# Products of ones in TensorE's waits, 192-column last chunks, and one token block turned first, in a two-block transformer kernel

## The diff under test

PE gets `keep_warm(bank, n)`: n fp32 products of a 128x128 and a 128x256 piece of `ones` into the bank that its next products overwrite. In all 326 of them stand ahead of waits. In `turn_block` the wait for the bank now stands ahead of the wait for the rows, and the ones between the two. In a network, PE turns only token block 0 first, starts `gate_up(0)` on it, and turns block 1 after half of its 24 products. The last chunk of the four networks of the first block gets 2 x 192 columns. On DVE, `layer_norm` calls `x_lo(0)` ahead of the last two instructions of block 1, ACT interleaves to suit, and one slab behind the network of the second block is split earlier. At the start one DMA is issued later and one earlier.

```diff
+            def by_tokens2(bank, x, k, b, w, first, width, start, stop):
+                h, l = (t[:, first:first + 512].rearrange("p (s f) -> p s f", s=2)[:, :, 0:width] for t in w)
+                out = bank.rearrange("p (s f) -> p s f", s=2)[:, :, 0:width]
...
+            def keep_warm(bank, n):
+                for _ in range(n):
+                    mm(bank[:, 0:T], ones[:, 0:P], ones[:, 0:T], True, True)
+
+            def turn_block(src, b, warm=0):
                 for dh in range(2):
+                    bank = unit("dve", "x2_ready")
+                    if dh == 0:
+                        keep_warm(bank, warm)
                     pe.wait_ge(S["u_ready"], c.next("u_ready"))
-                    bank = unit("dve", "x2_ready")
...
+            def ffn(src, chunks, warm, last=WIDE):
+                turn_tokens(src, 1, (warm[0],))
                 def gate_up(k):
                     w = [slab(), None]
                     for b in range(2):
                         bank = unit("act", "h_mul")
+                        if k == 0 and b == 0:
+                            keep_warm(bank, warm[1])
                         for i in range(KT):
                             if k == 0 and i % 4 == 0:
                                 pe.wait_ge(S["x2_ready"], c.next("x2_ready"))
                             if b == 0 and i == 4:
+                                if k == 0:
+                                    turn_block(src, 1)
                                 w[1] = slab()
...
+            def small_weights(bank, warm):
+                keep_warm(bank, warm)
                 pe.wait_ge(S["sw_ready"], c.next("sw_ready"))
...
             def layer1(l):
-                turn_tokens(u3)
-                ffn(CHUNKS)
-                turn_tokens(u3)
-                small_weights(unit("dve", "dve_free"))
+                ffn(u3, CHUNKS, (0, 3) if l else (0, 20), LAST)
+                turn_tokens(u3, 2, (8, 18))
+                small_weights(unit("dve", "dve_free"), 7)
...
-                turn_tokens(u3)
-                ffn(CHUNKS)
+                ffn(u3, CHUNKS, (2, 3), LAST)
...
-                    turn_block(u3, b)
+                    turn_block(u3, b, (14, 6)[b])
...
-                small_weights(unit("dve", "dve_free"))
+                small_weights(unit("dve", "dve_free"), 6 if l else 20)
...
                 if l == LAYERS - 1:
+                    turn_tokens(ht3, 2, (20, 20))
                     route()
                     moe()
                 else:
-                    ffn(CHUNKS)
-                    turn_tokens(ht3)
+                    ffn(ht3, CHUNKS, (20, 3))
+                    turn_tokens(ht3, 2, (8, 20))
...
+                bank = unit("dve", "top_logits")
+                keep_warm(bank, 4)
                 pe.wait_ge(S["logits_out"], c.next("logits_out"))
...
+                bank = unit("dve", "dve_free")
+                keep_warm(bank, 14)
                 pe.wait_ge(S["sel_ready"], c.next("sel_ready"))
...
+                            keep_warm(bank, 18 if i == 0 else 0)
                             pe.wait_ge(S["x2_ready"], c.next("x2_ready", 2 * BLOCKS[i]))
...
+            keep_warm(dveb[:, 0, :], 24)
-            turn_tokens(ht3)
+            turn_tokens(ht3, 2, (2, 8))
             if layers2:
                 pe.wait_ge(S["tab_in"], 16)
...
             def layer_norm(turned=True):
+                    if b and turned:
+                        x_lo(0)
                     dve.wait_ge(S["dev_ready"], c.next("dev_ready"))
...
+                    if b == 0:
+                        ahead(c.get("slab") + 1)
                 if turned:
-                    x_lo(0)
                     x_lo(1)
```

More of the change, by code:

```diff
@@ L28 @@
 CHUNKS = 11
+LAST = 2752 - (CHUNKS - 1) * WIDE
 M_HEADS = 4
@@ L605, in turn_block, with turn_tokens @@
                     m.then_inc(S["t_full"], 1)
-            def turn_tokens(src):
+            def turn_tokens(src, blocks=2, warm=(0, 0)):
                 c.align()
[L609 to L613, removed]
+                for b in range(blocks):
+                    turn_block(src, b, warm[b])
+            def ffn(src, chunks, warm, last=WIDE):
+                turn_tokens(src, 1, (warm[0],))
                 def gate_up(k):
@@ L622, in gate_up @@
                             if b == 0 and i == 4:
+                                if k == 0:
+                                    turn_block(src, 1)
                                 w[1] = slab()
-                            m = by_tokens(bank, x2v, i, b, w[i // 4], i % 4 * 512, 512, i == 0, i == KT - 1)
+                            if k == chunks - 1 and last < WIDE:
+                                m = by_tokens2(bank, x2v, i, b, w[i // 4], i % 4 * 512, last, i == 0, i == KT - 1)
+                            else:
+                                m = by_tokens(bank, x2v, i, b, w[i // 4], i % 4 * 512, 512, i == 0, i == KT - 1)
                             if b == 1 and i == 3:
@@ L1297, in stdbuf, with ffn @@
                 return std[:, (k % 2) * 512:(k % 2 + 1) * 512]
-            def ffn(chunks, scaled, beside=None):
+            def ffn(chunks, scaled, beside=None, last=WIDE):
                 c.align()
@@ L1318, in ffn @@
                             o = (k % 2) * 512 + b * T
-                            go(SIL[c.block][:, o:o + T], actb[:, b, 0:T], ACT.Silu,
+                            w = last if k == chunks - 1 else WIDE
+                            go(SIL[c.block][:, o:o + w], actb[:, b, 0:w], ACT.Silu,
                                scale=rinv_t[:, b:b + 1] if scaled else 1.0).then_inc(S["sil_ready"], c.one("sil_ready"))
@@ L1431, in layer1 @@
                     x_hi(b)
+                    if b == 0 and l == 0:
+                        ahead(1)
                 roots(0, 2)
-                ffn(CHUNKS, True, lambda k: split_small() if k == 5 else None)
+                if l == 0:
+                    load_gain()
+                    load_small(0)
+                ffn(CHUNKS, True, lambda k: split_small() if k == 5 else None, last=LAST)
                 c.align()
@@ L1665, in layer1 @@
                     load_gain()
-                ffn(CHUNKS, True, lambda k: split_small() if k == 5 and l == LAYERS - 1 else None)
+                ffn(CHUNKS, True, lambda k: split_small() if k == 5 and l == LAYERS - 1 else None, last=LAST)
                 c.align()
@@ L1851, in layer2 @@
                 c.align()
+                ahead(c.get("slab") + 1)
                 deviations()
-                x_hi(0)
-                x_hi(1)
                 if l == LAYERS - 1:
@@ L1971, in rms_late @@
                            ALU.mult).then_inc(S["u_ready"], c.one("u_ready"))
+                    if into is None:
+                        if b:
+                            x_lo(0)
+                            ahead(c.get("slab") + 1)
+                            x_lo(1)
+                        continue
+                    if b == 0 and early:
+                        ahead(c.get("slab") + 1)
                     x_lo(b)
@@ L2017, in layer_norm, with ffn @@
                             ALU.mult, ALU.add).then_inc(S["u_ready"], c.one("u_ready"))
+                    if b == 0:
+                        ahead(c.get("slab") + 1)
                 if turned:
-                    x_lo(0)
                     x_lo(1)
-            def ffn(chunks, up_scale, beside=None):
+            def ffn(chunks, up_scale, beside=None, last=WIDE):
                 c.align()
@@ L2031, in ffn @@
                             o = (k % 2) * 512 + b * T
-                            STT(HF[c.block][:, o:o + T], actb[:, b, T:2 * T], up_scale(k, b), SIL[c.block][:, o:o + T],
+                            w = last if k == chunks - 1 else WIDE
+                            STT(HF[c.block][:, o:o + w], actb[:, b, T:T + w], up_scale(k, b), SIL[c.block][:, o:o + w],
                                 ALU.mult, ALU.mult).then_inc(S["h_mul"], c.one("h_mul"))
```

45 lines of the change are left out of this document (25 added, 20 removed).

## The program it belongs to

```python
h = h + 0.5 * swiglu(rmsnorm(h, ffn1_norm), ffn1_w_gate, ffn1_w_up, ffn1_w_down)   # 1024 -> 2752 -> 1024
u = rmsnorm(h, mix_norm)
z = u @ w_in                       # mLSTM heads, sliding-window attention, gates
h = h + merged @ w_out
h = h + 0.5 * swiglu(rmsnorm(h, ffn2_norm), ffn2_w_gate, ffn2_w_up, ffn2_w_down)
h = h + jax.nn.sigmoid(rmsnorm(h, ple_norm) @ ple_gate_w) * (p_i @ ple_proj_w)
```

```python
x = layer_norm(DN_ALPHA * x + token_mixer(x, ...), ln1_g, ln1_b)
f = swiglu_2(x, ...) if layer == 0 else moe_swiglu(x, ...)     # 1024 -> 2816 -> 1024; 8 experts, top 2
x = layer_norm(DN_ALPHA * x + f, ln2_g, ln2_b)
```

## The kernel as it stood

| | |
|---|---|
| median of 3 runs | 3251.95 us |
| time of the profiled execution | 3254.55 us |
| its span, first to last instruction | 3252.8 us |
| PE busy | 3054.0 us (94%) |
| DVE, ACT busy | 1965.0 us (60%), 1622.3 us (50%) |
| mean granted clock of PE | 0.971 |
| DMA | 601.23 MB, mean 185 GB/s |

### Its profile

One profiled execution on the slowest core, in us unless ns is written; L12 is line 12 of the kernel. 1 busy time (PEld: TensorE's weight loads), 2 busy tenths in 40 slices (PEclk: granted clock), 3 DMA queues, 4 the chain that ended last, 5 costly groups with the idle time before them and its releaser, 6 DMA issues.

```text
span 3252.8 us, 41152 instructions
## 1 busy us (share of the span) xinstructions
PE 3054.0 (94%) x16748; PEld 2631.4 (81%) x16748; DVE 1965.0 (60%) x2080; ACT 1622.3 (50%) x1748; POOL 33.0 (1%) x32
## 2 busy tenths in 40 slices
PE   6989999999989999998889978979999999999997
PEld 5879998877879998877877868868878888888886
DVE  4546665455546666554665456564585467548888
ACT  4446654444446664445434445333464356446775
POOL 0000000000000000000100001000000000000000
PEclk9999999999999999998999989989999999999999
DMA  5534344544534344553234532154685567557995
GB/s 203 189 124 169 143 169 175 184 181 151 192 131 165 137 170 167 194 181 127 78 111 170 182 129 78 52 196 179 218 303 218 183 255 296 193 183 287 366 349 214
DMA packets 84848, 601.23 MB, mean 185 GB/s; under 512 B 9408, under 2 KB 10176, under 8 KB 13120
## 3 DMA queue, kind: packets, MB, share of 16 engines
q1 hardware_dynamic: 80928, 586.75, 49.3%
q10 hardware_dynamic: 3744, 11.95, 1.0%
HBM read 597.61 MB, written 1.05 MB: 184 GB/s over the span
## 4 chain that ended last, share of the span: by engine, by line
PE 88%; DVE 7%; ACT 3%; issue 1%; DMA 1%; ACTq 0%; DVEq 0%; SPq 0%
PE actb L517 50%; PE acc L517 23%; PE dveb L517 12%; DVE wl L1898 2%; ACT wh L1237 2%; PE dveb L603 1%; PE dveb L635 1%; PE dveb L678 1%; DVE x L1943 0%; DVE ht L1957 0%; PE acc L797 0%; DVE mix_r L2121 0%; DVE ht L2016 0%; DMA gain<-rows_w 0%; DVE U L2463 0%
## 5 line engine op out<-in xcount | busy, mean ns | idle before, releaser
L1898 DVE TENSOR_TENSOR wl<-raw,wh 128x2048 fp32r<-128x2048 f32 x407 | 932.7, 2293 | 641.8 <-ACT wh L1237 639.1
L517 PE MATMUL actb<-wh,x 128*128 128x512 f32 (+1 forms) x3888 | 1114.2, 368 | 11.3 <-DVE wl L1898 11.3
L1237 ACT ACTIVATE wh<-raw 128x2048 fp32r<-128x2048 f32 x407 | 777.8, 1913 | 526.8 <-PE acc L517 280.5
L517 PEld LDWEIGHTS actb<-wh,x 128*128 128x128 f32 x3888 | 708.1, 190 | 133.5 <-DVE wl L1898 11.9
L517 PE MATMUL actb<-wl,x 128*128 128x512 f32 (+1 forms) x1944 | 712.6, 367 | 0.0
L517 PE MATMUL acc<-wh,x2m 128*128 128x512 f32 x2104 | 687.4, 397 | 10.4 <-DVE mix_r L2121 5.5
L517 PEld LDWEIGHTS acc<-wh,x2m 128*128 128x128 f32 x2104 | 395.2, 188 | 92.1 <-issue 6.6
L1898 DVE TENSOR_TENSOR wl<-mix,wh 128x2048 fp32r<-128x2048 f32 x150 | 343.8, 2292 | 175.8 <-ACT wh L1237 172.6
L517 PEld LDWEIGHTS actb<-wl,x 128*128 128x128 f32 x1944 | 369.5, 190 | 58.8
L517 PE MATMUL acc<-wl,x2m 128*128 128x512 f32 x1052 | 410.2, 390 | 0.0
L1237 ACT ACTIVATE wh<-mix 128x2048 fp32r<-128x2048 f32 x150 | 287.5, 1917 | 176.3 <-PE acc L517 90.8
(11 more groups left out here) (371 smaller groups left out, 2820.1 us busy)
## 6 DMA issues: line engine op xcount, KB each, us to landing
raw<-stream SPq DMA_DIRECT2D x293, 1024.0 KB, 4.8
mix<-experts SPq DMA_DIRECT2D x150, 1024.0 KB, 4.8
raw<-experts SPq DMA_DIRECT2D x114, 1024.0 KB, 4.8
gain<-rows_w ACTq DMA_DIRECT2D x16, 512.0 KB, 4.2
mix<-const ACTq DMA_DIRECT2D x1, 1216.0 KB, 5.2
ht<-x_t SPq DMA_DIRECT2D x1, 1024.0 KB, 4.8
mix<-gmlp_w ACTq DMA_DIRECT2D x2, 512.0 KB, 5.9
out<-ht SPq DMA_DIRECT2D x2, 512.0 KB, 2.7
```

The source lines that it names most:

```text
L517: return pe.matmul(out, lhs, rhs, start=start, stop=stop, skip_group_check=True)
L1237: go(wh[:, d * SLAB:(d + 1) * SLAB], raw_at(m), ACT.Copy).then_inc(S["hi_done"], c.one("hi_done"))
L1898: TT(wl[:, d:d + SLAB], raw_at(m), asf(wh[:, d:d + SLAB]), ALU.subtract).then_inc(S["lo_done"], c.one("lo_done"))
```

## Forecast, written ahead of the run

PE was taken to bound the kernel, with 88% of the chain, and idle waits lower its clock. Terms -10.2 - 18.3 - 2 + 14.2 + 11.3 + 3 + 22 + 1 = +21 on 3252 gave 3273; range 3250 to 3302.

## On the chip

Run time went up by 1.1%.

The changed kernel takes 3287.34 us (median of 4 runs, 3286.67 to 3289.2), the kernel before 3251.99 (4 runs of the same comparison): ratio 1.011, 95% interval 1.0092 to 1.0127. It is 35 us slower; 21 were forecast, and 3287 lies inside the range of 3250 to 3302.

A forecast was written before the change was run, and what follows sets the result against it.

The forecast's parts named there:

- the third rival: Late waits leave the clock low, so ones at mixers and first expert cost 0.86 each: 23 us more, 3296; chance 0.14.
- The first rival: A product of ones is one pass, 0.12 us, so 180 late ones cost 56 us less: 3217; chance 0.12.
- The second: Late stages give back a third to a half of 47.5 us (mixers, second block's start, last layer): 3249 to 3257; chance 0.08.
- PE's busy time: Sign in the profile after: it should rise by about 326 x 0.43 = 140 us, with mean clock above 0.971.
- Last chunks: Four times 48 products of 384 columns in place of 512 save 2.56 us each, together -10.2.
- Network starts: Four starts of the first block's networks: block 0's products wait for block 0 alone, -4.9, -4.9, -4.0 and -4.5, sum -18.3.
- the first per-layer gate: 14 and 6 ones fill idle time at the gate, so products run faster: -1 us a layer, sum -2.
- Mixers: First-block mixer, two layers: 18 and seven ones behind releases delay the gates, +7.1 us a layer, 14.2 in all.
- Second block's start: 8 ones ahead of the turning and 20 behind the constants' DMA, less faster gate products: +11.3 us, bounds +8.6 and +19.6.
- Last layer: Ones at both turnings, in the routing and ahead of the first expert delay the chain: +22 us, bounds 18 and 28.
- Behind the second block's network: 20 and six ones start the gates some 10 us later; earlier split and faster products return part: +3, bounds +1 and +10.
- The start: Kernel start: 24 ones ahead of the rows, 20 behind the first split slab; +1 us, bounds -2 and +4.

The follow-up runs named there:

- the one with ones in the free bank: 339 fp32r ones ahead of waits, in a free `actb` bank, and 2 more fp32 ones, added to the kernel with ones only where the table showed a gain: 3192.17 us.
- the kernel with ones only where the table showed a gain: Changed kernel keeping ones only at the per-layer gate, second layer's first network, second networks and ahead of the second block's network: 3208.8 us, ratio 0.9863.

## Review

### Why the prediction was right, point by point

The direction and the mechanism stand: ones behind the wait that ends last delay what follows by 0.43 us each, and by more where the clock is low, up to the 0.81 of the 8 at 1489.17. The sizes of several steps were off, and the 14 us between 21 and 35 fit the range because it reached up to the third rival. The first rival, one pass per product, is out by the 0.43 of the row at 2128.52; the kernel with fp32r ones shows what would have come of it. That its 3217 is the very number of the rival is luck: 70 us fell away where 56 were reckoned, from 3287 and not from 3273. The second, losses returned by slack, does not hold: it wanted a third to a half of 47.5 us back, and the mixers, the second block's start and the last layer lost 52.0 in the table. The third, the low clock behind late waits, is half true: the 8 ones at 1489.17 had a mean clock of 0.53, four groups 0.76 to 0.83, two 1.00. The 18 of the mixers cost 0.53 each, not 0.86.

Of the signs that the prediction named, one came short: PE's busy time rose by 106 us where 140 were reckoned; 10 of the missing are the narrower last chunks, the rest was not taken apart.

Last chunks: forecast -10.2, measured -10.1. The chain of the profile after has 48 products of 384 columns in 8.35, where 8.32 was reckoned, in the first two networks:

```profile
188.71 8.35 PE actb L518 x48
...
689.33 8.35 PE actb L518 x48
```

Network starts, with the first per-layer gate: -19.3 forecast, and -4.85, -5.00, -3.71 and -3.93 measured, -17.5 together. At layer 1's second network the step came as forecast, -4.9; 3.95 of it is block 0's place, by the kernel that turns both first. Most of the miss is the start of layer 2's first network. The prediction put it at -4.9 as well, with the 23.74 us of layer 1's products; its own row in the kernel before is shorter:

```profile
766.81 22.57 PE actb L517 x96
```

Its step, without the gate ahead of it, was -3.5.

Mixers: +7.1 each was forecast, +9.2 and +8.7 came. The term mis-sized is the 18 ones, taken at 0.43 each, 7.7; they took 9.57 (221.81 to 231.38), at a mean clock of 0.82, PE having been idle for 3.1 us. The rest of that step, 4.95 from turning to gate products for 5.1, held.

Second block's start: +10.3 with its per-layer gate, +12.6 measured. The term mis-sized is the 8 ones ahead of the turning, taken at 3.4 us; they took 6.5, at a mean clock of 0.53. The 20 behind the constants took 10.2 (1502.01 to 1512.23) where 11.3 had been reckoned.

Last layer: +22, +21.5 measured; the first 20 ones, the second 20 and the 14 as reckoned.

Behind the second block's network: +3 forecast, +6.3 measured. The gates' start came 10.9 later where some 10 were reckoned, and the 20 ones took what was forecast (11.4 for 11.1). What failed is the give-back: 7.0 were expected of the slab's split and of the 48 products behind it, which in the kernel before stand in the chain between the gates and the next products,

```profile
1925.45 1.90 ACT wh L1237
...
1927.37 2.30 DVE wl L1898
...
1929.81 8.58 PE dveb L517 x48
```

and 4.5 came (10.9 less 6.3). In the chain after, the earlier split stands ahead of the release of the bank, which the sum left out, and behind the gates another slab's split has taken its place:

```profile
1905.98 2.20 DVE wl L1936
...
1939.15 1.90 ACT wh L1266
```

From the end of that one (1941.07, 2.29) the chain passes through DVE to PE at 1947.60, and the 48 products are no part of it. How the 4.5 divide between the two was not tried.

The start: +1 forecast, +0.05 measured, and the step was wrong all the same. It had left the earlier rows and the earlier split at "a few us", and the ones at about the same; they are 12 and 12. The right number came of two errors of one size.

The sum was +21, and the profiled executions differ by 32.1. The 11 between them are 3.7 in the mixers, 3.3 behind the second block's network, 2.3 at the second block's start, 1.8 at the network starts and 1.5 in the last mixer, less 0.5 in the last layer and 1 at the start. The step in the last mixer is in the changed kernel and in five of the experiments, and not in the kernel without ones, the one with fp32r ones, or the one with ones in the free bank. The windows over that stretch, in the changed kernel and in the one without ones, show it as TensorE's clock:

```profile
2019.00:2030.00 11.00, 9.29 (x54) 9.03 (x55) 5.35 (x12) 3.15 (x5) 1.87 (x2) 0.69 0.25 96
```
```profile
1967.30:1978.30 11.00, 8.12 (x68) 7.96 (x69) 6.52 (x12) 5.77 (x9) 2.56 (x2) 1.00 0.28 98
```

The same code ran at a mean clock of 0.69 in one and 1.00 in the other. Why it fell in some of the kernels stays open.

### What to carry to other kernels

Work that only holds a clock belongs ahead of the wait, on a buffer that is free by itself, and must end before the wait does; behind the wait it costs its full time, and more where the clock has fallen. Take the price of such an instruction from a row of the same type: the fp32 product here, 0.43, costs three and a half times the fp32r one, 0.12. When a change bundles a gain and a loss in one stage, a stage that looks unchanged is no sign that nothing happened; run it without one of the two.

### What the runs showed of the hardware

The same 339 products moved from ahead of their waits to just behind cost 53 us, 0.16 us each. One takes 0.12 at the high clock, and 0.21 is what such a product took at a granted clock of 0.50 (three from 1561.37 to 1562.01 in the kernel before). With them ahead the mean clock rose from 0.978, in the kernel with ones only where the table showed a gain, to 0.989, and the kernel went from 3209 to 3192. So 17 us were to be had back in the waits by these products, and 19 together with the fp32 ones that stood ahead of a wait before.
